# A hybrid Mamba-2 and attention layer on eight cores: loads, transposes and small operations reordered inside the steps

**Trace summary.** The page is one execution under the profiler, slowest core; times in us unless marked ns, Lnnn a source line. Parts: engine busy times, 40 slices in busy tenths (PEclk is TensorE's granted clock), DMA queues, the critical chain, the costliest instruction groups (busy, mean ns, idle before and its releaser), DMA issues.

```text
span 1620.7 us, 53657 instructions; the slowest of 8 cores (1599.6 to 1620.7 us)
## 1 busy us (share of the span) xinstructions
PE 1469.6 (91%) x15812; PEld 1008.8 (62%) x15812; DVE 1232.5 (76%) x2912; ACT 1153.4 (71%) x2606; POOL 701.2 (43%) x923
## 2 busy tenths in 40 slices
PE   2898888899999999999999968899999999999996
PEld 2677677678778778777778744444444444444443
DVE  5566666458888888888888777688878888887884
ACT  5576666548888888888887775566666666666664
POOL 3111111113333323323223235577777777777775
PEclk9899999999999999999999979999999999999998
DMA  8699999538999999999998888667666766666763
GB/s 229 156 220 256 233 275 265 147 90 166 214 209 213 214 213 206 215 212 215 202 200 161 201 220 251 161 179 176 170 170 182 182 179 178 189 178 167 175 172 105
DMA packets 482136, 313.91 MB, mean 194 GB/s; under 512 B 406688, under 2 KB 419328, under 8 KB 481152
## 3 DMA queue, kind: packets, MB, share of 16 engines
q1 hardware_dynamic: 481856, 310.47, 81.4%
HBM read 139.60 MB, written 72.88 MB: 131 GB/s over the span
## 4 chain that ended last, share of the span: by engine, by line
PE 57%; issue 11%; DVE 11%; ACT 7%; DMA 7%; SPq 4%; POOL 2%; DVEq 1%; ACTq 0%; POOLq 0%
PE PJ L629 20%; PE PJ L1796 9%; PE PJ L1814 6%; PE QP L794 4%; PE QP L1855 3%; DVE Lt L2009 3%; PE PX L700 2%; PE PX L816 2%; PE QP L700 2%; SPq L489 2%; DMA pT<-P 2%; PE QP L1842 2%; DMA Bt<-xbcT 2%; DVE y L2047 2%; DVE CBm L1999 1%
## 5 line engine op out<-in xcount | busy, mean ns | idle before, releaser
L629 PE MATMUL PJ<-hT,w_sb 128*128 128x256 bf16 x4128 | 497.5, 275 | 20.5 <-DVE w_sb L1151 9.5
L629 PEld LDWEIGHTS PJ<-hT,w_sb 128*128 128x128 bf16 x4128 | 400.3, 99 | 84.1 <-issue 26.3
L1303 DVE CUSTOM_DVE_ANT_0 LG<-QP,biasQ_sb,nsk 128x384 f32<-128x384 f32 (+1 forms) x512 | 287.5, 608 | 53.9 <-PE QP L794 44.2
L996 ACT ACTIVATE P<-LG,nm 128x384 bf16<-128x384 f32 (+1 forms) x512 | 305.8, 599 | 29.4 <-DVE nm L1303 27.5
L1814 PE MATMUL PJ<-wo,catT 128*128 128x512 bf16 x1024 | 243.5, 382 | 5.0 <-DMA catT<-catbf 4.8
L1796 PE MATMUL PJ<-wzg,hTc 128*128 128x512 bf16 x1024 | 243.0, 380 | 0.9 <-ACT pT L1003 0.9
L2009 DVE SCALAR_TENSOR_TENSOR Lt<-QP,CBm 128x512 bf16<-128x512 f32 x256 | 175.5, 686 | 59.3 <-ACT QP L1916 50.1
L1814 PEld LDWEIGHTS PJ<-wo,catT 128*128 128x128 bf16 x1024 | 99.0, 98 | 118.2 <-issue 9.0
L1796 PEld LDWEIGHTS PJ<-wzg,hTc 128*128 128x128 bf16 x1024 | 97.6, 97 | 114.7 <-issue 8.9
L1916 ACT ACTIVATE QP<-QP 128x512 f32<-128x512 f32 x256 | 148.9, 582 | 16.2 <-PE QP L1855 16.0
L1547 POOL TENSOR_TENSOR rsx<-rsx,cf 128x2 f32<-128x2 f32 x32 | 34.7, 1083 | 210.7 <-DVE rsx L1174 210.7
(11 more groups left out here) (176 smaller groups left out, 3015.9 us busy)
## 6 DMA issues: line engine op xcount, KB each, us to landing
xf<-x SPq DMA_DIRECT2D x60, 512.0 KB, 5.0
stg<-w_in SPq DMA_DIRECT2D x34, 512.0 KB, 9.0
xr<-x SPq DMA_DIRECT2D x32, 512.0 KB, 4.7
os<-ob SPq DMA_DIRECT2D x31, 512.0 KB, 4.2
oc<-os SPq DMA_DIRECT2D x31, 512.0 KB, 5.3
out<-fin SPq DMA_DIRECT2D x31, 512.0 KB, 3.4
xbcs<-xbcT SPq DMA_DIRECT2D x32, 384.0 KB, 4.0
xbc<-xbcs SPq DMA_DIRECT2D x32, 384.0 KB, 4.1
```

The lines of the kernel that those rows point to most:

```text
L629: m = pe.matmul(out[:, c * 256:(c + 1) * 256].rearrange("p (a b) -> p a b", a=2), w_sb[:, kc, col + c * 128:col + (c + 1) * 128], hT[t % 3 ...
L996: ac.activation(P4[g % 3][:, (q % 2) * 2 + par, c0:384], LG[q % 5][:, par, c0:384], AF.Exp, scale=-1.0, bias=nm[m % 2][:, h:h + 1], accum_ ...
L1303: dv.tensor_tensor_reduce(out=LG[q % 5][:, par, c0:384], in0=QK[2 * (q % 2) + par][:, c0:384], in1=biasQ[:, h, c0:384], scale=-1.0, scalar ...
```

**Timings so far.**

- time, median of 3 (lowest, highest): 1623.38 us (1618.88, 1744.86)
- time of the profiled execution: 1621.79 us
- its span, slowest core (all cores 1599.6 to 1620.7): 1620.7 us
- TensorE busy: 1469.6 us, 91%
- VectorE busy: 1232.5 us, 76%
- ScalarE busy: 1153.4 us, 71%
- GpSimd busy: 701.2 us, 43%
- chain that ended last: TensorE, issue, VectorE, ScalarE, DMA: 57%, 11%, 11%, 7%, 7%

**Reference program.**

```python
h = rms_norm(x, norm_in_g)                       # (4, 8192, 1024)
proj = einsum('bsd,de->bse', h, w_in)            # z, xbc, dt, q, k, v, ga
xbc = silu(conv5(xbc) + conv_b)                  # depthwise, 5 taps
xs, Bm, Cm = split(xbc)
y_fwd = ssd_chunked(xh, dt_f, A_f, Bm, Cm)       # 16 heads, chunk 128, state 128
y_bwd = rev(ssd_chunked(rev(xh), rev(dt_b), A_b, rev(Bm), rev(Cm)))
y = y_fwd + y_bwd + d_skip * xh
y_ssd  = rms_norm(y * silu(z), ssd_norm_g)       # two groups of 512
o = windowed_gqa(q, k, v, rel_bias, sink)        # 16 heads, window 128
y_attn = rms_norm(o * silu(ga), attn_norm_g)
out = rms_norm(x + concat(y_ssd, y_attn) @ w_out, final_norm_g)
```

**Modification.** In far steps 2 to 13 the loads of x and B's transposes are issued ahead of the hT transposes of the same step; B's were last. The square of x writes its unused result to Sbf and no longer waits for hT in steps 4 to 16. The silu table is loaded ahead of the scaled copies hbf. In step 2 the copies hbf(3) move from VectorE to ScalarE. VectorE copies x3 ahead of the cumulative sums. In the forward sweep VectorE makes CBm of the next tile in slot 6, the residual add of the second half comes after Lt, and the residual's square and its scalar operation one slot later. In the last tile the output projection of the tile before is taken between its slots, and the queue's order there is adapted.

```diff
@@ sp_backward
+                if s == 6 and 2 <= t < NF - 1:
+                    if t == 2:
+                        sp_Bt(1)
+                        sp_x(5)
+                    else:
+                        sp_x(t + 3)
+                        sp_Bt(t - 1)
                 if s == (6 if t < NF - 1 else 10) and t + 2 < NS and t != 1:
                     sp_hT(t + 2, 0)
                 ...
-                if t < NF - 1 and t != 1 and s == 7:
-                    sp_x(t + 3 if t else 4)
+                if t == 0 and s == 7:
+                    sp_x(4)
...
-            if 1 <= t < NS:
+            if t == 1 or NF - 1 <= t < NS:
                 sp_Bt(t - 1)
@@ ac_sumsq
-        ac.wait_ge(s_hT[u], 16 * t)
-        ac.activation(hbf[u][:], xin(t, u)[:], AF.Square, accum_out=ssx[:, u:u + 1]).then_inc(s_ss, 1)
+        if 4 <= t <= NF:
+            junk = Sbf[u]
+        else:
+            junk = hbf[u]
+            ac.wait_ge(s_hT[u], 16 * t)
+        ac.activation(junk[:], xin(t, u)[:], AF.Square, accum_out=ssx[:, u:u + 1]).then_inc(s_ss, 1)
@@ ac_step_2
         ac_softplus(2)
+        ac_xp(2, 1)
         ac_sumsq(4, 0)
-        ac_xp(2, 1)
         ac_sumsq(4, 1)
+        ac_hbf(3, 0)
+        ac_hbf(3, 1)
+        ac_table(AF.Silu)
+        ac_silus(2)
         ac_hbf(4, 0)
         ac_hbf(4, 1)
-        ac_table(AF.Silu)
-        ac_silus(2)
@@ dv_far_step
-        if t == 2:
-            for u in range(2):
-                dv_hbf(3, u)
-        dv_var(t + 2)
+        if t > 2:
+            dv_var(t + 2)
         dv_Smul(c)
         dv_xp(t, 2)
         dv_Sadd(c, 1, 0)
+        if t == 2:
+            dv_var(4)
         dv_Sadd(c, 1, 1)
+        dv_xp(t, 3)
         dv_cs(t)
-        dv_xp(t, 3)
@@ sp_forward
                 sp_tile_loads(i + 1)
+                if i == 1:
+                    sp_caty(0, 1)
                 sp_xB(i + 1)
...
-            if 1 <= i <= NTH:
+            if 1 <= i <= NTH and i != 1:
                 sp_caty(i - 1, 1)
+            if i == NTH - 1:
+                sp_xr(i)
+                sp_out(i - 2)
             if i < NTH:
                 sp_cato(i)
-            if 2 <= i:
+            if 2 <= i and i != NTH - 1:
                 sp_out(i - 2)
+            if i < NTH - 1:
+                sp_xr(i)
             if i < NTH:
-                sp_xr(i)
                 sp_caty(i, 0)
@@ pe_forward
+                if i == NTH - 1 and n in (1, 3):
+                    pe_out(i - 1, n // 2, 0)
+                if i == NTH - 1 and n == 7:
+                    pe_out(i - 1, 0, 1)
                 pe_PY(i, n)
-        for part in range(2):
-            for hf in range(2):
-                pe_out(NTH - 2, hf, part)
+        pe_out(NTH - 2, 1, 1)
@@ ac_forward
-                if n == 0 and i >= 2 and i != NTH:
+                if n == 0 and i > NTH:
+                    ac_fsq(i - 2)
+                if n == 1 and 2 <= i < NTH:
                     ac_fsq(i - 2)
@@ dv_forward
-                if n == 0 and i >= 2 and i != NTH:
-                    dv_res(i - 2, 1)
                 if own_i and 1 <= n <= 4:
                     dv_off(i, OXN[n])
                 if own_i and n < 7:
                     dv_Lt(i, n + 1)
-                if n == 2 and 1 <= i <= NTH:
-                    dv_vy(i - 1, 1)
-                if z_i and 1 <= n <= 4:
-                    dv_zg(i + 1, n - 1)
+                if n == 0 and i >= 2 and i != NTH:
+                    dv_res(i - 2, 1)
                 if n == 2 and i == NTH:
                     dv_res(i - 2, 0)
                     dv_res(i - 2, 1)
-                if n == (2 if i == NTH else 1) and i >= 2:
+                if n == 2 and 1 <= i <= NTH:
+                    dv_vy(i - 1, 1)
+                if n == 2 and 2 <= i < NTH:
+                    dv_vf(i - 2)
+                if z_i and 1 <= n <= 4:
+                    dv_zg(i + 1, n - 1)
+                if n == (2 if i == NTH else 1) and i >= NTH:
                     dv_vf(i - 2)
...
                         dv_Sadd2(i, 1)
-                        dv_vy(i, 0)
+                        if z_i:
+                            dv_CBm(i + 1)
+                            dv_vy(i, 0)
                 if n == 7 and i == NTH - 1:
                     dv_y(i, 1)
+                    dv_vy(i, 0)
...
                 if n == 7 and z_i:
-                    dv_CBm(i + 1)
                     dv_Lt(i + 1, 0)
                     dv_XXc(i + 1)
@@ po_forward
-            if 1 <= i <= NTH:
+            if 1 <= i < NTH:
                 po_yz(i - 1, 1)
...
+            if i == NTH - 1:
+                po_yz(i, 1)
             if i < NTH:
                 po.wait_ge(s_vy[0], i + 1)
```

More of the change, by code:

```diff
@@ L1164, in dv_taps @@
         return m
[L1166 to L1169, removed]
     def dv_var(t):
```

**Predicted.** The prediction took TensorE to bound the kernel nearly everywhere, so only its idle time could be won: 1621.79 - 11 (far steps) - 9 (forward) - 3 (tail) = about 1599 us; it predicted 1600 us, range 1588 to 1614.

**Outcome.** New time over old: 0.9763, so faster.

| | before | after |
|---|---|---|
| time, median of 4 (lowest) | 1621.13 us (1613.42) | 1581.98 us (1576.84) |
| profiled execution, its slowest core's span | 1621.79, 1620.7 us | 1576.84, 1575.8 us |
| spans of all cores | 1599.6 to 1620.7 us | 1562.4 to 1575.8 us |

The ratio is 0.9763, 95% interval 0.973 to 0.9796: faster by 2.4%, or about 39 us, where 21 were forecast and 1588 us was the low end of the range.

What follows compares the result with a forecast made beforehand.

Steps and rivals of the forecast that it cites:

- Forward sweep: Forward steps: Lt no longer queued behind CBm and the residual's add on VectorE, less part returned: -9 us of at most 16.
- Far steps: Far steps: x, then B's transposes, issued ahead of hT, square freed from hT, silu table loaded earlier: -11 us.
- a third of the idle: Far steps: share of TensorE's some 30 us of waits counted as winnable, since the DMA engines seemed full: -11 us.
- Tail: Kernel's end: 24 of 64 closing output matmuls (5.7 us) move into the last tile's gaps; cat's transposes then limit: -3 us.
- The other side: Far and forward steps: both gains become new waits, 1645 us; slower by over 2% had a chance of 0.03.

**Why the prediction was wrong in its size.**

**Cause of the outcome.** The kernel got faster by 2.4% because TensorE, which bounds it, waited less in two places: the forward sweep gave 23.3 us and the far steps 15.3 us of the 40.2 us by which the mean span of the eight cores fell. In the forward sweep VectorE now makes Lt before its residual add and with CBm already done, and an ordinary step fell from 19.30 to 18.36 us. In the far steps x is loaded earlier, the square of x no longer waits for hT, and the silu table is loaded earlier: the 11 steps from t = 3 to 14 fell from 186.7 to 174.9 us.

**Forward sweep: the step of the prediction that failed.** The prediction counted 9 us "of at most 16" for it, the bound being TensorE's reported wait for Lt (the decay mask that VectorE makes for each slot's matmuls), 15.2 us, less a part that it expected back. That bound was wrong. The idle column counts from the modelled end of a matmul, and that end lies after the point at which the next one starts when nothing hinders it: the row says 0.28 us, the next start comes after 0.12. From start to start each forward step lost 0.55 us behind CBm (0.33 us reported in the median step) and 0.40 us behind the residual's add (0.23 us reported), 0.94 us in all and so 26 us in the 28 steps from tile 3 to tile 31. The change took both away. With CBm alone put back in its old place the first gap returned (0.61 us start to start), an ordinary step took 18.92 us and the 28 steps 11.0 us more; with the residual's add alone put back the second gap returned (0.43 us), an ordinary step took 18.69 us and the 28 steps 5.9 us more. The two together make 0.56 + 0.33 = 0.89 of the 0.94 us; the rest, and whether the later square has a share in it, is open. The mechanism was named rightly for both; the term was mis-sized, 9 us for 23.3. The Trainium skill, "Perfetto Trace Analysis", section "Identifying the Most-Contended Engine", warns that a matmul's busy share is a poor measure of how near TensorE is to its limit, since matmuls are pipelined. The trace agrees: TensorE was busy for 194.01 of 200 us, which leaves 3%, and a step still had 0.94 us of 19.3, or 4.9%, to give.

**Forward sweep: what was given back.** The prediction expected the z matmuls to wait for the bank that the later add frees. They do not: no such wait is in the trace after. What came is a wait of the output projection for the transposes of cat, its input: 7.6 us in 500 us on the slowest core, up to 2.2 us at a time, and 5.4 us in the 28 steps as the mean of the cores, where it was 0.6 before the change. The change to the queue's order in this sweep lies only at the ends, and the transposes waited for took 3.6 to 5.3 us from issue to landing on the slowest core; so this looks like the old transposes meeting a faster step. When a step is made slower it shrinks: to 2.2 us with CBm put back, to 3.9 with the residual's add put back. Whether VectorE's later operations on y, now behind CBm, have a share in it was not tried. The 0.94 us of an ordinary step is thus only 0.73 us on average.

**Far steps.** -11 us was forecast and -15.3 us measured; the direction and the path were right (x's load held up behind hT's transposes on the queue), as ScalarE's wait for x before the square, 12.3 us before and 0.2 after, shows. Two steps of the argument failed. First, the DMA engines' busy share of 1.03 to 1.10 was read as full, and only a third of the idle counted for it; at a share of 1.10 to 1.11 they then moved 287 to 321 GB/s instead of 235 to 277. Second, it did not see that the parts hang together: it named each of them but not that each alone is enough to hold the step. The far steps t = 3 to 14 took 184.5 us before and 174.5 after (medians of the cores), and with only the queue's order put back they took 188.3, with only the square's wait for hT put back 185.2, with only the table load put back 186.3. Each of the three alone brings back the old pace (in the first case 3 to 5 us may be a lower granted clock), so the gain belongs to the three together. With table and wait both back it was 191.9, worse than before the change: x ahead of hT makes hT late, and a square that still waits for hT waited 17.0 us.

**Tail.** -3 us was forecast and -1.3 us measured. The prediction moved 24 of the 64 closing output matmuls (5.7 us) into the last tile's gaps and said that the others would then wait for the last transposes of cat. They do; it counted too little for that, and nothing for a longer last tile. The end of the kernel after the change, TensorE only:

```profile
1551.41 0.28 PE L1890 MATMUL PX<-xB,Lt 128*128 128x64 bf16 x4
1552.56 0.28 PE L1890 MATMUL PX<-xB,Lt 128*128 128x64 bf16 x4 [0.87 <-DVE Lt L2027]
1552.79 3.44 PE L1828 MATMUL PJ<-wo,catT 128*128 128x512 bf16 x8
1556.02 0.42 PE L1890 MATMUL PX<-xB,Lt 128*128 128x64 bf16 x4
1556.25 1.95 PE L1828 MATMUL PJ<-wo,catT 128*128 128x512 bf16 x8
1560.57 3.61 PE L1828 MATMUL PJ<-wo,catT 128*128 128x512 bf16 x16 [2.38 <-DMA catT<-catbf]
1565.21 3.61 PE L1828 MATMUL PJ<-wo,catT 128*128 128x512 bf16 x16 [1.03 <-DMA catT<-catbf]
```

Of the 5.7 us that moved, 2.38 + 1.03 come back as waits for cat: the closing matmuls took 12.6 us instead of 15.5. From the last tile's CB matmuls to them it was 19.9 us instead of 18.0, with one group of eight moved matmuls at the lower clock, 3.44 instead of 1.89 us. No run isolates the tail; this is read from the trace.

**The other side.** The prediction gave a way to 1645 us, in which B's transposes hold hT and the later add holds the z bank; its own terms (0.5 us in 32 steps and 1 us in 12) add up to 28 us, or 1650 us. It did not come about. That hT lands later is shown only by the kernels in which the square waits for it again (17.0 and 21.1 us); in the changed kernel the square is free of that wait, and no wait for hT is among TensorE's.

**What to carry to other kernels.**

- On an engine whose rows overlap, measure a stall from start to start against the same pair of instructions in an unhindered slot; the reported idle gave 0.33 us for a loss of 0.49 us and 0.23 for one of 0.39, and in the whole sweep 15.2 us for 26.
- Where a step is held by several waits of nearly the same length, price them together: undoing any one of three edits here gave the whole 10 us back, so one of them alone on the old kernel might well have shown nothing (that was not tried).
- Before a transfer is moved ahead of another on one queue, look for who waits for the one that is now later, and free it in the same edit.

**What the runs showed of the hardware that was not expected.**

- A DMA busy share of 1.0 to 1.1 in this kernel is no ceiling on the bytes: at a share of 1.10 the far steps moved 263 GB/s before and 287 and 321 after, with the same kinds of transfers.
- Two matmul rows overlap by 0.16 us here (0.28 us of row, 0.12 us to the next start), and the idle column is short by that much at each wait: 0.33 us for 0.49, 0.23 us for 0.39.
